# Roots as exp(-ln/2) on ScalarE, branch A's norm inside attention, selection and squares placed anew, in a four-layer kernel

## The diff under test

In the second block every Sqrt on ScalarE with a reciprocal on VectorE becomes an Ln and an Exp with scale -0.5 on ScalarE. Branch A's mean, variance, root and Silu leave the end of the mixer and become side work of the latent attention that follows; the Silu of the gate of branch B moves forward in the mixer. In the first block one gate projection moves from attention A to the end of the projection stage, index scores are made four per job, 41 selection rounds run in the projection stage, and the other seven at the end of attention B. In the second tail GpSimd adds the squares of the last norm.

```diff
-    EARLY, WITH_B, SELECTED = 21, 9, 38
+    EARLY, WITH_B, SELECTED = 22, 9, 41
...
-            first = 2 * (j - FIRST_IDX)
-            return range(first, first + 2) if 0 <= first < len(IDX) else ()
+            first = 4 * (j - FIRST_IDX)
+            return range(first, first + 4) if 0 <= first < len(IDX) else ()
...
                     mm.then_inc(sem("tile_done"), 1)
+                pe.wait_ge(sem("sin_done"), NR)
+                dense(pe, weights, banks[2][:, :], u_all)
...
-                    if j >= FIRST_IDX + 3:
-                        selection.rounds(2 if j < 11 else 3, (j - FIRST_IDX - 1) // 2)
+                    if j >= FIRST_IDX + 2:
+                        selection.rounds(4 if j < 11 else 3, j - FIRST_IDX - 1)
                 selection.rounds(SELECTED - selection.done)
+                dve.wait_ge(sem("tile_done"), base + EARLY)
+                dve.tensor_tensor(S[:, GATE[0], :], banks[2][:, :], rs[:, :], ALU.mult).then_inc(sem("gate_scaled"), 1)
...
-                if step >= 2:
-                    selection[0].rounds(1)
-                if step == 4 * 2 * NT // 2:
-                    gate_scale(dve, base, WITH_B - 1, GATE[WITH_B - 1])
-                    selection[0].rounds(selection[0].total)
+                    gate_scale(dve, base, step // 2, GATE[step // 2 + 1])
+                if step >= 4 * NT - 3:
+                    selection[0].rounds(1 if step < 4 * NT else selection[0].total)
+                if step == 4 * NT:
+                    gate_scale(dve, base, WITH_B - 1, GATE[WITH_B])
...
                 for i, features in ((0, 256), (1, P)):
                     act.wait_ge(sem("latent_sum"), i + 1)
-                    act.activation(S[:, LATENT_R[i], :], banks[i][:, :], ACT.Sqrt, scale=1.0 / features, bias=eps).then_inc(sem("latent_root"), 1)
+                    r = S[:, LATENT_R[i], :]
+                    act.activation(r, banks[i][:, :], ACT.Ln, scale=1.0 / features, bias=eps).then_inc(sem("latent_log"), 1)
+                    act.wait_ge(sem("latent_log"), i + 1)
+                    act.activation(r, r, ACT.Exp, scale=-0.5).then_inc(sem("latent_rstd"), 1)
...
-                    act.activation(tmp[ROWS, RS + n % 2, :], banks[3][ROWS, :], ACT.Sqrt, scale=1.0 / 96, bias=eps[ROWS, :]).then_inc(sem("head_root"), 1)
+                    r = tmp[ROWS, RS + n % 2, :]
+                    act.activation(r, banks[3][ROWS, :], ACT.Ln, scale=1.0 / 96, bias=eps[ROWS, :]).then_inc(sem("head_log"), 1)
+                    act.wait_ge(sem("head_log"), n - 2)
+                    act.activation(r, r, ACT.Exp, scale=-0.5).then_inc(sem("head_rstd"), 1)
...
                         r = tmp[ROWS, RS + j % 2, :]
-                        dve.reciprocal(r, r).then_inc(sem("rstd_ready"), 1)
-                        dve.wait_ge(sem("rstd_ready"), h + 1)
+                        dve.wait_ge(sem("head_rstd"), h + 1)
...
+            if step == 5:
+                for c in range(2):
+                    act.wait_ge(sem("centered"), c + 1)
+                    act.activation(S[:, A_SQ + c, :], S[:, TAP_A + c, :], ACT.Square).then_inc(sem("centered_square"), 1)
+            if step == 9:
+                act.wait_ge(sem("var_summed"), 1)
+                act.activation(S[:, A_R, :], banks[7][:, :], ACT.Ln, scale=1.0 / 256, bias=eps).then_inc(sem("a_log"), 1)
+                act.wait_ge(sem("a_log"), 1)
+                act.activation(S[:, A_R, :], S[:, A_R, :], ACT.Exp, scale=-0.5).then_inc(sem("a_rstd"), 1)
+            if step == 4 * NT + 5:
+                for c in range(2):
+                    act.wait_ge(sem("standard"), c + 1)
+                    act.activation(S[:, Y + c, :], S[:, TAP_A + c, :], ACT.Silu, scale=s2("ln_g", c), bias=s2("ln_b", c)).then_inc(sem("branch_a"), 1)
...
                 for g in range(4):
                     act.wait_ge(sem("cat_summed"), g + 1)
-                    act.activation(cat_r(g, 0, NT), banks[7 - g][:, 0:NT], ACT.Sqrt, scale=1.0 / 256, bias=eps).then_inc(sem("cat_column"), 1)
+                    act.activation(cat_r(g, 0, NT), banks[7 - g][:, 0:NT], ACT.Ln, scale=1.0 / 256, bias=eps).then_inc(sem("cat_log"), 1)
+                    act.wait_ge(sem("cat_log"), g + 1)
+                    act.activation(cat_r(g, 0, NT), cat_r(g, 0, NT), ACT.Exp, scale=-0.5).then_inc(sem("cat_rstd"), 1)
...
                 run_pool(pool)
+                weights.split_low(pool, ffn + 1)
+                for c in range(1, KC):
+                    hf.add(pool, c)
+                    if c == 4:
+                        weights.split_low(pool, ffn + 2)
...
                     hf.low(dve, c)
-                    if c >= 1:
-                        hf.add(dve, c)
```

More of the change, by code:

```diff
@@ L923, in build @@
     VB = (24, 25, 26, 56)
-    GATE = (40, 41, 42, 43, 44, 45, 46, 47, 52, 24, 25, 26, 56, 53, 54, 55)
+    GATE = (40, 41, 42, 43, 44, 45, 46, 47, 52, 53, 24, 25, 26, 56, 54, 55)
     OA_PARTS, OB_PARTS = [(16 + k, 20 + k) for k in range(4)], [(32 + k, 36 + k) for k in range(4)]
@@ L1091, in _ @@
                     act.activation(S[:, VB[i], :], bank[:, :], ACT.Copy, scale=col[:, R_COL + i:R_COL + i + 1]).then_inc(sem("vb_evac"), 1)
+                weights.split_high(act, base + EARLY + 2)
             @block.vector
@@ L1184, in _ @@
                         pool.tensor_tensor(T3[(j - 1) % 2], tmp[:, T1 + (j - 1) % 2, :], tmp[:, T2 + (j - 1) % 2, :], ALU.add).then_inc(sem("sum_done"), 1)
-                    if FIRST_IDX + 2 <= j <= FIRST_IDX + 6 and (j - FIRST_IDX) % 2 == 0:
-                        i = (j - FIRST_IDX) // 2
+                    if FIRST_IDX + 1 <= j <= FIRST_IDX + 3:
+                        i = j - FIRST_IDX
                         pool.wait_ge(sem("index_sum"), 4 * i)
@@ L1230, in side_dve @@
                 if step % 2 and step // 2 < WITH_B:
-                    gate_scale(dve, base, step // 2, GATE[step // 2])
-                if step >= 2:
-                    selection[0].rounds(1)
-                if step == 4 * 2 * NT // 2:
-                    gate_scale(dve, base, WITH_B - 1, GATE[WITH_B - 1])
-                    selection[0].rounds(selection[0].total)
+                    gate_scale(dve, base, step // 2, GATE[step // 2 + 1])
[3 more added lines that the diff above has]
+                    gate_scale(dve, base, WITH_B - 1, GATE[WITH_B])
         def side_pool(pool, n):
@@ L1250, in attention_a @@
         base = layer * FIRST_TILES + EARLY + WITH_B
-        n_gates = 2 * KC - WITH_B
+        n_gates = 2 * KC - WITH_B - 1
         first_gate = 2 * 8 * NT // 2 - 4 * n_gates + 2
@@ L1295, in side_dve @@
             if step >= first_gate + 3 and (step - first_gate - 3) % 4 == 0 and n < n_gates - 1:
-                gate_scale(dve, base, n, GATE[WITH_B + n])
+                gate_scale(dve, base, n, GATE[WITH_B + 1 + n])
             if step == 8 * NT:
@@ L1782, in scan_values @@
                     if hd == 4:
-                        pe.wait_ge(sem("latent_root"), 2)
+                        pe.wait_ge(sem("latent_log"), 2)
                     off = OFF[:, hd % 2 * 1024:]
@@ L1830, in branch_b_sums @@
                         pe.matmul(banks[6 + c][:, :], cst("heads"), PT[:, 0, c, :], start=True, stop=True).then_inc(sem("b_sum"), 1)
[L1832 to L1843, removed]
                 for j in range(len(jobs) + 1):
@@ L1872, in _ @@
                         else:
-                            pe.wait_ge(sem("head_root"), n - 3)
+                            pe.wait_ge(sem("head_log"), n - 3)
                             pe.matmul(banks[3][ROWS, :], cst("ones")[ROWS, 0:96], tmp[ROWS, SQ + n % 2, :], start=True, stop=True).then_inc(sem("head_sum"), 1)
@@ L1880, in _ @@
                 mm.then_inc(sem("v_projected"), 1)
-                mean()
-                variance()
                 pe.wait_ge(sem("v_evac"), 2)
@@ L1941, in _ @@
                             plain_copies(lv, half)
+                act.wait_ge(sem("evacuated"), N)
                 for c, slot in enumerate((CQ, CQ + 1, CKV)):
-                    act.wait_ge(sem("tile_done"), base + N)
                     act.activation(S[:, LATENT_SQ[c], :], S[:, slot, :], ACT.Square).then_inc(sem("latent_square"), 1)
@@ L1964, in _ @@
                         act.activation(LATENT[hd - 4][0], S[:, (CQ, CQ + 1, CKV)[hd - 4], :], ACT.Copy).then_inc(sem("latent_high"), 1)
+                for c in range(2):
+                    act.activation(S[:, G + c, :], S[:, G + c, :], ACT.Silu).then_inc(sem("silu_g"), 1)
                 for c in range(4):
@@ L2000, in _ @@
                         act.wait_ge(sem("eps_ready"), 1)
-                        act.activation(col[:, QUERY_R:QUERY_R + 16], banks[3][:, 0:16], ACT.Sqrt, bias=col[:, EPS96:EPS96 + 1]).then_inc(sem("head_root"), 1)
+                        r = col[:, QUERY_R:QUERY_R + 16]
+                        act.activation(r, banks[3][:, 0:16], ACT.Ln, bias=col[:, EPS96:EPS96 + 1]).then_inc(sem("head_log"), 1)
```

(70 more changed lines are left out.)

## The computation

```python
# first block, per layer: a top-k (128 keys per row) chooses what branch A attends to
iscore = jnp.where(causal[None], iscore, -jnp.inf)
_, sel = lax.top_k(iscore, k_top)
...
mix = jax.nn.sigmoid(gate_a) * (o_a @ w_branch_a) + jax.nn.sigmoid(gate_b) * (o_b @ w_branch_b)

# second block: every norm is a reciprocal root
def rms_norm_2(x, g):
    y = xf * lax.rsqrt(jnp.mean(xf * xf, axis=-1, keepdims=True) + EPS)
...
def conformer_conv(ua, dw_w, dw_b, ln_g, ln_b):      # branch A of the mixer
    h = depthwise_conv(h, dw_w, dw_b)                # 31 taps
    h = layer_norm(h, ln_g, ln_b)
    return jax.nn.silu(h)
...
def mla(ud, cos, sin, qa_g, wuq, kva_g, wukv, qn_g, kn_g):   # branch D: latent attention
    q = (rms_norm_2(cq, qa_g) @ wuq).reshape(b, s, MLA_HEADS, MLA_NOPE + MLA_ROPE)
    kv = (rms_norm_2(ckv, kva_g) @ wukv).reshape(b, s, MLA_HEADS, MLA_NOPE + MLA_V)
    ...
    q = rms_norm_2(q, qn_g)
    k = rms_norm_2(k, kn_g)
    ...
    return blocked_attention(q, k, v).reshape(b, s, MLA_HEADS * MLA_V)
```

## Where the time went without the edit

| | |
|---|---|
| time, median of 3 runs | 3520.4 us (3517.76 to 3525.31) |
| the profiled execution | 3518.99 us, span 3517.2 us |
| TensorE busy | 3220.4 us (92%) |
| GpSimd busy | 1575.6 us (45%) |
| VectorE busy | 1671.7 us (48%) |
| ScalarE busy | 1436.2 us (41%) |
| mean granted TensorE clock | 0.948 |

### Profiler output for the unedited kernel

The page is one execution under the profiler, slowest core; times in us unless marked ns, Lnnn a source line. Parts: engine busy times, 40 slices in busy tenths (PEclk is TensorE's granted clock), DMA queues, the critical chain, the costliest instruction groups (busy, mean ns, idle before and its releaser), DMA issues. The chain is left out here.

```text
span 3517.2 us, 39165 instructions
## 1 busy us (share of the span) xinstructions
PE 3220.4 (92%) x14620; PEld 2502.2 (71%) x14620; DVE 1671.7 (48%) x2524; ACT 1436.2 (41%) x2281; POOL 1575.6 (45%) x870
## 2 busy tenths in 40 slices
PE   7978899999997899999999968899999986879999
PEld 6655688878765577887878735578887862758877
DVE  2774347731258433774246783433313766443320
ACT  4736433323384553333343444432223344352221
POOL 4623545544563354554465232344445432334444
PEclk8989999999898999999999978999999997889999
DMA  3111233333221122333322101223333200213333
GB/s 111 61 54 43 72 92 100 97 96 98 73 65 54 38 63 94 96 97 98 103 90 79 37 12 42 60 84 97 96 102 97 67 19 18 69 50 98 96 96 102
DMA packets 73740, 265.09 MB, mean 75 GB/s; under 512 B 8656, under 2 KB 9168, under 8 KB 73168
## 3 DMA queue, kind: packets, MB, share of 16 engines
q1 hardware_dynamic: 73552, 262.59, 24.1%
HBM read 260.46 MB, written 2.10 MB: 75 GB/s over the span
## 5 line engine op out<-in xcount | busy, mean ns | idle before, releaser
L359 POOL TENSOR_TENSOR low<-raw,high 128x1024 fp32r<-128x1024 f32 x482 | 1170.3, 2429 | 1299.5 <-ACT high L350 1276.7
L374 PE MATMUL bank<-slot_r,low 128*128 128x512 f32 (+2 forms) x3636 | 1435.2, 395 | 0.0
L375 PE MATMUL bank<-slot_r,high 128*128 128x512 f32 (+2 forms) x3636 | 1432.6, 394 | 0.0
L373 PE MATMUL bank<-slot_r,high 128*128 128x512 f32 (+1 forms) x3316 | 1340.5, 404 | 99.7 <-POOL low L359 22.4
L350 ACT ACTIVATE high<-raw 128x1024 fp32r<-128x1024 f32 x482 | 507.3, 1054 | 848.0 <-PE bank L375 813.9
L373 PEld LDWEIGHTS bank<-slot_r,high 128*128 128x128 f32 x3316 | 637.1, 192 | 286.8 <-issue 69.5
L374 PEld LDWEIGHTS bank<-slot_r,low 128*128 128x128 f32 (+1 forms) x3636 | 696.6, 192 | 149.0 <-issue 9.4
L375 PEld LDWEIGHTS bank<-slot_r,high 128*128 128x128 f32 (+1 forms) x3636 | 695.9, 191 | 149.7
L1568 DVE SCALAR_TENSOR_TENSOR tmp<-padded,small,tmp 128x512 f32<-128x512 f32 x176 | 210.0, 1252 | 0.0
L834 POOL TENSOR_SCALAR tmp<-tmp,stat 128x512 f32<-128x512 f32 (+3 forms) x128 | 71.6, 559 | 193.8 <-DVE stat L809 170.0
L698 PE MATMUL bank<-slots 64*128 64x256 f32 (+4 forms) x384 | 95.8, 508 | 44.5 <-PEq L320 40.7
(11 more groups left out here) (308 smaller groups left out, 3751.3 us busy)
## 6 DMA issues: line engine op xcount, KB each, us to landing
raw<-w SPq DMA_DIRECT2D x482, 512.0 KB, 3.6
slots<-x_in SPq DMA_DIRECT2D x4, 512.0 KB, 6.5
slots<-mem_in SPq DMA_DIRECT2D x2, 1024.0 KB, 4.9
out<-slots SPq DMA_DIRECT2D x8, 256.0 KB, 4.5
const<-const_in SPq DMA_DIRECT2D x1, 1073.5 KB, 10.6
padded<-p_in SPq DMA_DIRECT2D x2, 512.0 KB, 4.9
tmp<-masks_in SPq DMA_DIRECT2D x1, 512.0 KB, 11.4
small<-small SPq DMA_DIRECT2D x2, 231.5 KB, 2.7
```

The source lines that it names most:

```text
L359: pool.tensor_tensor(self.low[:, t % PARTS, :], self.raw[:, t % RING, :], self.high[:, t % PARTS, :].bitcast(F32), ALU.subtract).then_inc( ...
L373: pe.matmul(acc, lhs[0], rhs[1], start=first, stop=False)
L374: pe.matmul(acc, lhs[1], rhs[0], start=False, stop=False)
L375: return pe.matmul(acc, lhs[0], rhs[0], start=False, stop=last)
```

## Measured

About level: a run takes 0.28% more time than it did.

The changed kernel takes 3530.22 us (median of 14 runs, 3524.58 to 3533.07) against 3518.94 us for the kernel before beside it: ratio 1.0028, 95% interval 1.0019 to 1.0036. It is slower by 11.3 us. The profiled execution has a span of 3530.8 us.

What follows compares the result with a forecast made beforehand. The prediction took VectorE to set the pace at the end of the second block's mixer. Its terms summed over two layers, 2 x (-4 + 5 - 4 - 6 - 2) = -22 us, to about 3500 us, range 3455 to 3530.

Steps and rivals of the forecast that it cites:

- The first block: First block: early gate filling idle time and leaving attention A, -6 us per layer net; selection outside attention B's steps, -2.
- the gate that fills an idle time: First block: the early gate fills the idle half of 180 to 200 us and leaves attention A, -6 us per layer net.
- the selection that leaves attention B: First block: selection outside attention B's steps gives another -2 us per layer.
- A pair costs ScalarE a load in front of each of its two functions: Second block: with a load on every return to Ln, a pair takes about 3.8 us of ScalarE against 0.63.
- The rope loop: Second block's mixer: seven pairs put 22 us on ScalarE, yet the loop ends about when it did before.
- The norm's move: Second block: branch A's norm off the mixer's end saves about 10 us, attention gives back about 6; 4 left per layer.
- The tail's loads: Second block's tail: four tiny roots and one for the memory gain up to ten loads, about +5 us per layer.
- GpSimd's additions: Second block's tail: GpSimd takes seven additions of 0.68 us off VectorE's chain, -4 us per layer.
- The forecast's strongest way to the slower side: Second block: loads lengthen ScalarE's chain by 8 us more per layer, latent roots delay the scan's copies by 7; about 3530 us.

## Afterwards

### Why the prediction was wrong

A gain of about 20 us was forecast (3500 us); the kernel became 11.3 us slower. **The main cause is the burst of four index scores per job in the first block's projections**: with two per job again, the masks and selection rounds going back with them and all else as changed, the kernel took 3503.8 us, 16.0 us under the kernel before, so the burst costs 27 us. The second cause is the table loads of the new pairs in the second block: with an Exp in place of each Ln there, so that nothing is loaded between (the norms are then not computed), it took 3495.83 us, 35 us less than the changed kernel.

- **The first block was forecast at -8 us per layer; it came out at +3 and +6.** This is the step that failed. The forecast counted the gate that fills an idle time and the selection that leaves attention B, and put the third thing this part of the change does, the doubled rate of index scores, at nothing without a reason. The scores have two PSUM banks; the third score of a job waits for a Relu which stands behind a root pair with two loads of 1.28 us. TensorE, which never waited for it before, waits 8.9 us per layer. After the waits its granted clock, 1.00 throughout 80 to 120 us before, is a mean of 0.83, with part of the time at the lower level of 1.2 GHz. Against two scores per job that is some 9 us of idle time and some 6 us of slower matmuls per layer. With the loads of the projections' pairs taken out (an Exp in place of the Ln) the waits fall from 17.8 to 9.8 us over both layers, the projections by 13.8 of the 28 us that the burst costs there, and the kernel to 3513.43 us. So in the projections the loads are about half of it; the rest is what still stands ahead of the Relu and the chain through two banks.
- **The rest of the first block did what was forecast, and more.** Without the burst the projections were 3 us shorter than before the change, although TensorE does the gate there (24 matmuls, whose starts span 5.2 us): behind the stage's barrier it had waited 10.1 us, with VectorE at the selection until 195 us, and now waits 2.3. Attention B fell by 5 to 6.5 us per layer, attention A by about 2. That is some 11 us per layer in these three stages against 8 forecast.
- **A pair costs ScalarE a load in front of each of its two functions: right.** 62 further loads are in the trace, and in the rope loop ScalarE is busy 19.61 of 20 us where VectorE was. The Trainium skill, "ScalarE: Activation LUTs", section "Table sets: the hidden batching unit", says that Ln and Exp in a row need one load, since one set holds both. The trace disagrees: a pair in the rope loop has two, the second of 1.28 us between the Ln and the Exp.
- **The rope loop was forecast to end when it did before; its key half took 30.1 us against 25.9** (on VectorE, from the end of the fifth job's first product to the end of the last key's). The query columns' and branch B's pairs come first in ScalarE's list, and VectorE waits 10.85 us for the first key root behind their six loads. With Sqrt and reciprocal back in the mixer, each mixer was 3.7 us shorter and the kernel took 3524.25 us. It is the loads that make the pairs dear: without them the first mixer took 247.9 us, against 257.2 with Sqrt and reciprocal and 260.9 with the loads.
- **The norm's move was forecast at -10 us at the mixer's end and +6 in attention; it was -11 and +11.** The mixer's end after the loop shrank from 18.2 to 7.2 us. In attention the two loads in the middle stop the steps, TensorE waits 3.54 us there, and the next 16 matmuls on the values take 5.68 us where they took 3.65, at a granted clock of 0.64 instead of 1.00. The last Silu with its load stands alone at the end, 2.8 us. With the norm back in the mixer the kernel took 3523.88 us. Without the second block's loads attention is 3.9 us shorter, so loads are a third of this term; the slow matmuls stay (5.35 us).
- **The tail's loads were forecast at +5 us; on balance they cost next to nothing.** With the pairs' loads taken out each tail was 0.3 us shorter. The forecast counted ten loads for five small roots; with the pairs of the key and the query, which it left out, there are twelve more per tail. Not all of them are hidden behind TensorE: in the second tail it waits 7.27 us for the weights that are split behind the query's pair (4.82 before the change), and 5.85 without the loads, but the matmuls after it then run at a lower granted clock (0.63 against 0.71). GpSimd's additions were forecast at -4 us per tail; each tail is 3 us shorter, and in the second that gain lies in the stretch with the additions, 23.0 us before and 20.0 after, where a step on VectorE lost 0.6 us. Three 128x512 reciprocals of 3.3 us left VectorE in the tail too, one of them on the chain that ended last, and were not counted; in the second tail 1.3 us were gained where the key's went and 2.3 lost where the query's pair stands.
- The forecast's strongest way to the slower side gave 3530 us, the measured time, but for a reason that bore only a small part of it: longer ScalarE chains in the second block. With the first block's changes alone the kernel was already 8.3 us slower. The second block adds 3 us by the runs and about 5 by the stages. That the number fits is luck.
- What stays open: 2 us more in the second layer's tail of the first block, whose code did not change and where TensorE's waits are the same in both traces.

### What to carry to other kernels

A root as exp(-ln/2) was cheaper here than Sqrt and reciprocal only without the table loads: look for the load rows between them in a trace that already has such a pair, and if they are there, count two loads and two passes per root. Work that is off the critical path by its engine's busy share can still stand in front of something urgent in that engine's list: when a change raises a rate per step, count the buffers that the step has, and see what is queued ahead of the instruction that frees one. When an edit has several parts, price each of them, also those that look like bookkeeping.

### What the runs showed of the hardware that was not expected

- A table load takes 1.28 us and the next function starts 0.01 us after it (load at 2063.51, Ln at 2064.80). The Trainium skill, "ScalarE: Activation LUTs", section "What ACT_TABLE_LOAD costs", gives about 1283 ns for the load, which the trace agrees with, and about 1380 ns for a drain beside it, which no row here shows.
- ScalarE's Copy and Square between the pairs bring no loads of their own: with an Exp in place of every Ln in the second block, 115 loads are left of 177, and one per layer in the rope loop, ahead of its first root.
- The 16 matmuls on the values of a head pair took 3.65 us at a granted clock of 1.00 and 5.68 us at 0.64. The two waits just ahead of them do not settle which: the fast ones came after 1.11 and 1.35 us, the slow ones after 3.54 and 1.56 us, but 5.35 us (clock 0.69) were measured after 0.84 and 1.57 us, with the second block's loads taken out. What decided it stays open.
